# A two-layer diffusion backbone on eight cores: the first projection stage takes the context chunk first

## The diff under test

In layer 0 the projection stage takes the chunks in the order 4, 0, 1, 2, 3 and not 0, 1, 2, 3, 4; layer 1 keeps its order. Everything that spoke of the chunk before or after now goes by this order: the graph of the plan, the waits for buffers that the chunk before used, the norm made ahead of the first chunk, and the list of norms from which input tiles get their ring slots. The number and the shapes of all instructions stay.

```diff
-NORMS = [(st, l, ci) for st, l in STAGES if st != 'A' for ci in range(5 if (st, l) != ('F', 1) else 4)]
+PORD = [(4, 0, 1, 2, 3), (0, 1, 2, 3, 4)]
+NORMS = [(st, l, ci) for st, l in STAGES if st != 'A' for ci in (PORD[l] if st == 'P' else range(5 - l))]
 NIDX = {k: i for i, k in enumerate(NORMS)}
+
+
+def chunk_before(l, ci):
+    i = PORD[l].index(ci)
+    return PORD[l][i - 1] if i else None
+
+
+def chunk_after(l, ci):
+    i = PORD[l].index(ci)
+    return PORD[l][i + 1] if i < 4 else None
 
 
...
-        self.items = [(l, ci, nm, j) for ci in range(5) for nm, j in proj_items(l, ci)]
+        self.items = [(l, ci, nm, j) for ci in PORD[l] for nm, j in proj_items(l, ci)]
...
-        for ci in range(5):
+        for ci in PORD[l]:
+            was_ci, next_ci = chunk_before(l, ci), chunk_after(l, ci)
...
-            nk0, nk = ('P', l, ci), ('P', l, ci + 1)
+            nk0, nk = ('P', l, ci), ('P', l, next_ci)
...
-            if ci < 4:
-                M = CH[ci + 1][1]
+            if next_ci is not None:
+                M = CH[next_ci][1]
...
-                    self.node('act' if l else 'pool', 'xs', (nk, i), 0.18 + M * 0.00083 if l else 0.15 + M * 0.0016, [('xq', (nk, i))] + [('xs', (nk, i - 1))] * (i > 0) + ([('z', k) for k in self.items if k[1] == ci - 1 and k[2] in
+                    self.node('act' if l else 'pool', 'xs', (nk, i), 0.18 + M * 0.00083 if l else 0.15 + M * 0.0016, [('xq', (nk, i))] + [('xs', (nk, i - 1))] * (i > 0) + ([('z', k) for k in self.items if k[1] == was_ci and k[2] in
...
-                        needs = [('xh', (nk0, i)) for i in range(8)] if ci else []
+                        needs = [('xh', (nk0, i)) for i in range(8)] if was_ci is not None else []
...
-                        needs += [('st', (l, ci - 1, 'uk', i)) for i in range(4)]
+                        needs += [('st', (l, was_ci, 'uk', i)) for i in range(4)]
...
-                        needs += [('st', (l, ci - 1, 'uqn', i)) for i in (2 * j, 2 * j + 1)]
+                        needs += [('st', (l, was_ci, 'uqn', i)) for i in (2 * j, 2 * j + 1)]
...
-                    self.node('dve', 'cp', k, v, [('sq', k)] + [('ro', (l, ci - 1, 'kro', i)) for i in (0, 1)] * (nm == 'kr') + [('ro', (l, ci - 1, 'qro', j))] * (nm == 'uqr'))
+                    self.node('dve', 'cp', k, v, [('sq', k)] + [('ro', (l, was_ci, 'kro', i)) for i in (0, 1)] * (nm == 'kr') + [('ro', (l, was_ci, 'qro', j))] * (nm == 'uqr'))
...
-                        was = ('ro', (l, ci - 1, 'qro', g_)) if nm == 'uk' else ('ro', (l, ci, 'kro', g_))
+                        was = ('ro', (l, was_ci, 'qro', g_)) if nm == 'uk' else ('ro', (l, ci, 'kro', g_))
...
-                        needs += [('z', x) for x in self.items if x[1] == ci - 1 and x[2] in ('uqr', 'uqn')]
+                        needs += [('z', x) for x in self.items if x[1] == was_ci and x[2] in ('uqr', 'uqn')]
...
-                        needs += [('z', x) for x in self.items if x[1] == ci - 1 and x[2] in ('uk', 'uv')]
+                        needs += [('z', x) for x in self.items if x[1] == was_ci and x[2] in ('uk', 'uv')]
...
-            xm = XMP if before[0] == 'P' and before[2] else XM
+            xm = XMP if before[0] == 'P' and before[2] != PORD[before[1]][0] else XM
...
-            left([0, 1, 2])
+            left(PORD[l][:3] if l else PORD[l][:4])
...
-        fill(6, ('P', 0, 0))
-        pe_xstat(e, ('P', 0, 0), 6)
+        fill(6, ('P', 0, PORD[0][0]))
+        pe_xstat(e, ('P', 0, PORD[0][0]), 6)
...
-                        dst, was = sqkr, [(l, ci - 1, 'uk', x) for x in range(4)] if ci else []
+                        dst, was = sqkr, [(l, chunk_before(l, ci), 'uk', x) for x in range(4)] if ci != PORD[l][0] else []
...
-                        dst, was = sqr[j], [(l, ci - 1, 'uqn', x) for x in (2 * j, 2 * j + 1)] if ci else []
+                        dst, was = sqr[j], [(l, chunk_before(l, ci), 'uqn', x) for x in (2 * j, 2 * j + 1)] if ci != PORD[l][0] else []
...
-        act_xrs(e, ('P', 0, 0), 6)
+        act_xrs(e, ('P', 0, PORD[0][0]), 6)
...
-                        dst, was = krr, [(l, ci - 1, 'kro', x) for x in (0, 1)] if ci else []
+                        dst, was = krr, [(l, chunk_before(l, ci), 'kro', x) for x in (0, 1)] if ci != PORD[l][0] else []
...
-                        dst, was = zr[j], [(l, ci - 1, 'qro', j)] if ci else []
+                        dst, was = zr[j], [(l, chunk_before(l, ci), 'qro', j)] if ci != PORD[l][0] else []
...
-                    if ci:
-                        for f, v in most([(FULL[P.z[w]], FULL[P.z[w]][w]) for w in P.items if w[1] == ci - 1 and w[2] in ('uqr', 'uqn')]):
+                    if ci != PORD[l][0]:
+                        for f, v in most([(FULL[P.z[w]], FULL[P.z[w]][w]) for w in P.items if w[1] == chunk_before(l, ci) and w[2] in ('uqr', 'uqn')]):
...
-                    if ci:
-                        for f, v in most([(FULL[P.z[w]], FULL[P.z[w]][w]) for w in P.items if w[1] == ci - 1 and w[2] in ('uk', 'uv')]):
+                    if ci != PORD[l][0]:
+                        for f, v in most([(FULL[P.z[w]], FULL[P.z[w]][w]) for w in P.items if w[1] == chunk_before(l, ci) and w[2] in ('uk', 'uv')]):
...
-        dve_xtree(e, ('P', 0, 0))
+        dve_xtree(e, ('P', 0, PORD[0][0]))
...
-            dve_xh(e, ('P', 0, 0), k)
+            dve_xh(e, ('P', 0, PORD[0][0]), k)
...
-            pool_xsq(e, ('P', 0, 0), k)
+            pool_xsq(e, ('P', 0, PORD[0][0]), k)
...
-                if nm != 'uk' or ci:
-                    e.wait_ge(RO.h, RO[(l, ci - 1, 'qro', g) if nm == 'uk' else (l, ci, 'kro', g)])
+                if nm != 'uk' or ci != PORD[l][0]:
+                    e.wait_ge(RO.h, RO[(l, chunk_before(l, ci), 'qro', g) if nm == 'uk' else (l, ci, 'kro', g)])
...
-                sp_xload(e, ('P', 0, 0), ph, k)
+                sp_xload(e, ('P', 0, PORD[0][0]), ph, k)
```

## The program it belongs to

```python
def trunk_layer(x, xc, cond, cond_ctx, p, layer_idx, rows, cols, need_ctx):
    sh1, sc1, g1, sh2, sc2, g2 = ada_modulation(cond, p['ada_w'], p['ada_b'])
    csh1, csc1, cg1, csh2, csc2, cg2 = ada_modulation(cond_ctx, p['ada_w'], p['ada_b'])
    h = modulate(x, p['norm1_g'], sh1, sc1)
    hc = modulate(xc, p['norm1_g'], csh1, csc1)
    ...
def even_mixer(h, hc, p, rows, cols, need_ctx):
    cq, ckv, kr, qn, kn, vn = split_cols(h @ p['w_in'], EVEN_IN)
    ccq, cckv, ckr, cqn, ckn, cvn = split_cols(hc @ p['w_in'], EVEN_IN)
    q_a = mla_queries(cq, p['mla_qa_g'], p['mla_w_uq'], p['mla_qn_g'], rows, cols)
    k_a, v_a = mla_keys_values(ckv, kr, p['mla_kva_g'], p['mla_w_ukv'], p['mla_kn_g'], rows, cols)
    kc_a, vc_a = mla_keys_values(cckv, ckr, p['mla_kva_g'], p['mla_w_ukv'], p['mla_kn_g'], None, None)
    k_all = jnp.concatenate([k_a, kc_a], axis=1)
    ...
```

## Baseline

| what | value |
| --- | --- |
| time, median of 3 runs | 2804.45 us (2802.0 to 2806.67) |
| the profiled execution: its own time | 2805.27 us |
| the profiled execution: span of the slowest core (core 0) | 2803.7 us |
| spans of the eight cores | 2763.7 to 2803.7 us |
| PE busy | 2348.7 us, 84% |
| ACT, DVE, POOL busy | 1325.5, 933.9, 523.0 us |
| mean granted TensorE clock, core 0 | 0.947 |

### One profiled run, no edit

The page is one execution under the profiler, slowest core; times in us unless marked ns, Lnnn a source line. Parts: engine busy times, 40 slices in busy tenths (PEclk is TensorE's granted clock), DMA queues, the critical chain, the costliest instruction groups (busy, mean ns, idle before and its releaser), DMA issues.

```text
span 2803.7 us, 39750 instructions; the slowest of 8 cores (2763.7 to 2803.7 us)
## 1 busy us (share of the span) xinstructions
PE 2348.7 (84%) x11872; PEld 974.5 (35%) x11872; DVE 933.9 (33%) x1586; ACT 1325.5 (47%) x1829; POOL 523.0 (19%) x543
## 2 busy tenths in 40 slices
PE   0677738898887696999997888889898878999999
PEld 0222313333333243444456334222222223444444
DVE  2555613332334212232223565223233431323221
ACT  0455638898987110111111656887777751111110
POOL 3443111111111010311211797000001000110000
PEclk9989968999998798999998999999999989999999
DMA  9666379676679496967745432111112228413111
GB/s 179 146 148 139 81 132 144 109 140 119 128 157 149 130 256 144 120 133 116 115 107 134 139 105 75 32 31 57 49 57 76 80 63 264 142 57 94 50 53 53
DMA packets 299772, 315.77 MB, mean 113 GB/s; under 512 B 113264, under 2 KB 201456, under 8 KB 298608
## 3 DMA queue, kind: packets, MB, share of 16 engines
q1 hardware_dynamic: 154160, 236.88, 28.8%
q0 software_dynamic: 145408, 76.35, 22.7%
HBM read 324.06 MB, written 88.08 MB: 147 GB/s over the span
## 4 chain that ended last, share of the span: by engine, by line
PE 60%; DMA 10%; ACT 9%; issue 7%; SPq 6%; DVE 5%; POOL 2%; ACTq 0%; DVEq 0%; POOLq 0%; PEldq 0%; PEld 0%
PE ps L1197 20%; PE ps L1211 11%; PE ps L1109 9%; ACT arena L1319 6%; PE ps L1132 5%; PE ps L1075 4%; DMA arena<-xs 3%; DMA arena<-xT 3%; PE ps L1071 3%; PE ps L999 3%; PE ps L1115 3%; DMA arena<-l_ada_w 1%; SPq L1887 1%; SPq L1899 1%; SPq L1912 1%
## 5 line engine op out<-in xcount | busy, mean ns | idle before, releaser
L1319 ACT ACTIVATE arena<-ps 128x1024 bf16<-128x1024 f32 (+1 forms) x784 | 755.9, 1000 | 229.2 <-PE ps L1071 95.0
L1197 PE MATMUL ps<-arena 128*128 128x512 bf16 (+1 forms) x3168 | 651.5, 369 | 13.9 <-DMA arena<-wu_s 13.9
L1109 PE MATMUL ps<-arena 128*128 128x512 bf16 (+7 forms) x1712 | 486.1, 371 | 37.2 <-DVE arena L1627 24.2
L1197 PEld LDWEIGHTS ps<-arena 128*128 128x128 bf16 x3168 | 310.7, 98 | 353.8 <-issue 19.8
L1397 ACT ACTIVATE arena<-ps 128x512 bf16<-128x512 f32 (+1 forms) x198 | 113.6, 574 | 498.0 <-PE ps L1197 497.8
L1211 PE MATMUL ps<-arena 128*128 128x512 bf16 (+1 forms) x1584 | 325.8, 368 | 6.0 <-DVE arena L1671 5.6
L1671 DVE TENSOR_TENSOR arena<-ps,arena 128x512 bf16<-128x512 f32 (+1 forms) x198 | 131.0, 662 | 512.8 <-PE ps L1197 482.2
L999 PE MATMUL ps<-arena 128*128 128x512 bf16 (+1 forms) x936 | 218.1, 382 | 74.8 <-DVE arena L922 33.1
L849 POOL TENSOR_TENSOR arena<-arena 128x512 bf16<-128x512 f32 (+1 forms) x120 | 120.0, 1008 | 742.8 <-PE ps L1197 372.6
L1071 PE MATMUL ps<-arena 96*128 96x512 bf16 (+1 forms) x592 | 187.5, 400 | 70.2 <-ACT arena L1319 35.2
L1211 PEld LDWEIGHTS ps<-arena 128*128 128x128 bf16 x1584 | 154.6, 98 | 177.6 <-issue 12.2
(11 more groups left out here) (124 smaller groups left out, 2016.5 us busy)
## 6 DMA issues: line engine op xcount, KB each, us to landing
arena<-xs SPq DMA_DIRECT2D x288, 256.0 KB, 3.4
arena<-xT SPq DMA_DIRECT2D x96, 256.0 KB, 5.1
arena<-l_ada_w POOLq DMA_DIRECT2D x48, 512.0 KB, 7.9
xs<-arena SPq DMA_DIRECT2D x96, 256.0 KB, 2.3
wg_s<-l_ffn_w_gate POOLq DMA_DIRECT2D x44, 256.0 KB, 5.8
wu_s<-l_ffn_w_up POOLq DMA_DIRECT2D x44, 256.0 KB, 6.1
wd_s<-l_ffn_w_down POOLq DMA_DIRECT2D x44, 256.0 KB, 5.2
arena<-wg_s SPq DMA_DIRECT2D x44, 256.0 KB, 9.5
```

The source lines that it names most:

```text
L1109: ins = e.matmul(pb[bb][:, c0:c1], v, p_, start=begin, stop=fin, skip_group_check=True)
L1197: ins = e.matmul(pb[b][:, 0:N], w[:, f, c * 128:(c + 1) * 128], h[:, c, 0:N], start=(c == 0), stop=(c == 7))
L1319: e.activation(dst, src, AF.Exp, scale=SC[kind]).then_inc(FREE_A[b0].h, FREE_A[b0].up((l, 'u', g)))
```

## A guess before measuring

The prediction took the first chunk as bound by its loads, and no single engine after that. Terms of +33 us (norm exposed, start gain included), -30 (context chunk) and -9 (store lag) gave -6 us: 2799 us, range 2786 to 2814.

## Measured

New time over old: 1.0037, so close to no change.

With the context chunk first the kernel takes 2815.33 us (median) where the kernel before takes 2806.67 us beside it on the same chip. The ratio is 1.0037, with a 95% interval from 1.002 to 1.0053, so it is slower by about 10 us (0.0037 x 2806.67 = 10.4; by the interval 5.6 to 14.9). The forecast was 2799 us. In some executions the cores of one die run at a lower clock and take longer: these count in the medians but not in the ratios, and the one trace here that was taken in such an execution is read on the four cores of the other die.

A forecast was written before the change was run, and what follows sets the result against it.

The forecast's parts named there:

- the forecast of -6 us: Projection stage of layer 0: net change 33 - 30 - 9 = -6 us, with attention and the feed-forward only shifted.
- the exposed norm: First full chunk's norm, no longer hidden: about 45 us, so that chunk starts at 112 instead of 79, +33 us.
- the gain at the start: First chunk, bound by its loads: half the input bytes, so the first projection runs at about 67 instead of 79, 12 us.
- the gain at the end: End of the projection stage: the context chunk's 30 us are gone and the lag to the last store shrinks by 9.
- the way in which it would end slower: SyncE issues 16 loads between the context chunk's stores, stretching the norm from 45 to 60 us: +9 us, about 2813; chance 0.25.
- SyncE's lag: End of the stage: the time from the last projection to the last store shrinks by 9 us.
- The row that was read as a store at 355.84: After the last projections: SyncE still issuing stores at 356, 0.54 us each, taken as a sign that it is behind.

## Review

### Why the prediction was wrong

**The main cause.** Attention starts 10.1 us later with the context chunk first, and that is as much as the loss of 10.4 us. The first full chunk starts at 130.9 us instead of 78.1, 52.8 us later, while the rest of the stage got only 42.7 us shorter. Before the change the norm of the next chunk is made under a full chunk's 55 us of work. The kernel with the context chunk first makes the norm of a full chunk under the context chunk, which on core 1 is through with its own work at about 108.6, 36 us after its start; TensorE then waits 20.1 us (21.3 on the mean of the cores). Against the forecast of -6 us the miss is made of three terms: the exposed norm was taken 14.5 us too short, the gain at the start 5.3 us too large and the gain at the end 3.7 us too small (-6 + 14.5 + 5.3 - 3.7 = 10.1).

**Start of the first chunk: right in direction, too much.** I took 12 us for half of the input bytes; it was 6.7 (78.1 to 71.4). Beside the weights' traffic a load of half the bytes took as long to land as a whole one: in the second pass of the first norm on core 1 the median of eight from issue to landing is 8.0 us at 128 KB and 8.1 us at 256 KB. Most of what was won came ahead of it: of the 6.4 us on this core 4.3 were there when the first pass ended.

**The exposed norm: the step that failed.** The forecast put it at 45 us, read from the next norm in the kernel before. From the context chunk's start to the full chunk's start it took 59.5 us (130.9 - 71.4), 14.5 more. The 45 us were those of a norm hidden beside a full chunk, and they were carried over to one that runs beside the short context chunk. From its first square to its last multiplication it takes 33.3 us in the kernel before and 47.7 us after (mean of the cores), 14.5 more: 1.8 in the squares (11.2 to 12.9), 2.5 between the passes (5.3 to 7.7), where the sum stands in the engines' lists behind the context chunk's work, and 10.2 in the second pass (16.8 to 27.1). That pass is set by SyncE's list: the context chunk has as many stores and copies to issue as a full one, 52, at 0.48 to 0.61 us each, and after the change all 52 leave before the next chunk starts, where before only 34 to 37 of the first chunk's do (cores 0 and 1); the loads stand among them in the same list. On core 1 36 of them were issued between 97.9 and 122.6, among the loads of the second pass; in the kernel before 17 between 101.7 and 119.9. One load went out at 117.65 into a tile that was free at 110.56. With 16 more transfers for the same bytes the second pass took 35.5 us, the full chunk started 8.7 us later and the kernel took 1.0056 of the time before. With the 16 loads of this norm on GpSimd's queue the second pass took 20.5 us, the full chunk started 5.7 us earlier, attention 8.2 us earlier, and the kernel took 1.0014. The prediction had named just this as the way in which it would end slower, with an exposed norm of 60 us and about 2813 us, and gave 0.25 to slower. That these two numbers came so near (59.5 and 2815.33) is in part luck, since some 5 of the 59.5 us belong to a drain that it didn't have (below). It should have counted the transfers that SyncE issues for one chunk: 52 at about 0.58 us are some 30 us, and with 16 loads at 0.5 us some 38; that fits beside a full chunk's 54 us and not beside the context chunk's 36.

The kernel's own plan has the same error. The graph from which the lists are made gives the 52 transfers of a chunk 8.4 us in all (0.2 us for two copies, 0.2 for one store, 0.5 for two or four), where SyncE took 1.1 to 1.2 us for two and 2.4 for four. That the loads stand so far back in the list may come from this; a plan with the measured durations wasn't tried.

The Trainium skill, page "DMA: Bandwidth & Descriptors", section "Anatomy of one DMA — SWDGE (gpsimd) path", says that the DMA engines wait on no semaphore and that such a wait is taken by the issuing sequencer before it dispatches. The trace agrees: after the change SyncE sends eleven loads in a row on core 1 over 33 us, from 51.06 to 84.04, as tiles come free, though eight of them took it a median of 0.33 us each to start.

The same page, section "Issuing engines are not separate DMA queues", says that spreading transfers over engines saves only the time to start them, "which is usually small relative to the DMA itself". Here that time is not small, because many short transfers share one list: 16 more starts put the full chunk 8.7 us later with the bytes unchanged.

**A second part of the exposed norm that I didn't see.** GpSimd stands still from 49.6 to 80.6 us after the change, in a drain behind its memsets, until the projection weights that it had asked for have landed (core 1: the last of these loads was issued at 40.8 and the slowest took 38.8 us, which gives 79.6). On each of the eight cores the first square (80.3 to 83.3) runs 0.9 to 1.0 us after the time worked out in this way. Without the drain the first squares run 8.2 us earlier, the full chunk starts 4.8 us earlier and the kernel takes 1.0008 of the time before. With the context chunk last the drain costs nothing that shows: without it the second chunk's norm begins 8.5 us earlier, but the chunk starts at 132.6 and not 132.5, and the kernel takes 1.0000 of its time (0.9978 to 1.0022). The order exposes it. With the loads on GpSimd's queue and no drain together the kernel takes 1.0001 of the time before (0.9987 to 1.0015), clear of the 1.002 to 1.0053 of the change alone: the exposed norm carries the loss.

**The end of the stage: right, with another split.** I took 30 us for the context chunk and 9 for SyncE's lag, 39 in all; the stretch from the first full chunk to attention is 42.7 us shorter. On the mean of the cores the context chunk's 30.2 us are gone, the time from the last projection to attention falls by 6.2 us (30.1 to 24.0), and the four full chunks together take 6.3 us less (234.4 to 228.0). Of these 5.7 are in the last chunk, which the forecast left at about 52 us: with no norm beside it, it takes 47.3 us and not 53.0. The row that was read as a store at 355.84 is one of the small copies; for SyncE's time it is the same.

**The clock.** During the wait the granted clock is 0.50, and on core 1 the first eight matmuls after it take 3.57 us where later ones take 1.89; the first 24 take 7.95 us. The kernel before, whose first chunk also follows a wait, takes 7.23 us for the same 24 on this core, so little of this is new: it is a cost of the wait of 2 us or less, not a cause of its own.

**What position does.** With the order 0, 4, 1, 2, 3 the next norm is no shorter (54.6 us on core 1, against 46.5 with the context chunk first), but begins 9.6 us before the context chunk and not 8.3 after its start; TensorE waits 1.5 us, and the loss is not seen (ratio 0.9984, from 0.9927 to 1.0041). So it isn't the short chunk alone: at the head of the stage no full chunk runs ahead of it under which the next norm could begin.

**Open.** Why the full chunk still starts about 54 us after the context chunk with its loads on GpSimd's queue (53.8 us with the drain, 53.0 without) is not settled: there the loads waited for the drain, or without it behind the weights in their own queue. Loads on a queue with neither stores nor weights weren't tried.

### What to carry to other kernels

A short piece of work at the head of a pipelined stage starts earlier, but what it hides is only as long as itself: compare it with the whole of the next piece's preparation, by its length when exposed and not when hidden. An in-order queue that issues both loads and small stores is counted in transfers, not in bytes: multiply their number by the time of one issue (here 0.5 to 0.6 us) and compare it with the time in which they have to go out. Check the durations that a planned order is made from against the trace, above all those of starting transfers. Look for waits that a long piece hides today, such as a drain, before a short one is put in its place.

### What the runs showed of the hardware that was not expected

- GpSimd's drain after its memsets lasted until the weights asked for on its own queue had landed: on core 1 no squares until 80.61 us after the change, 1.0 us behind the last of these weights, and 89.18 before; without the drain the first ran at 72.02 and 80.74.
- Beside the weights' traffic a load of 128 KB took a median of 8.0 us to land and one of 256 KB 8.1 us (core 1, eight loads each).
- A load issued from GpSimd's queue at 66.64 us, behind the weights in the same queue, was used at 82.49 us, 0.8 us after the last of them had landed; in the kernel that kept the drain, where these loads went out after the weights were in, they landed in 3.4 us (median).
